# First expert's rows gathered by one-hot products on TensorE, idle products in its waits, and sums stored block by block

## The edit

The rows of expert 0 are no longer fetched and turned: 32 float32 products of h2 (128x128 each) with the one-hot matrix give them, turned, in PSUM. Their high and low parts are made in two halves. 8 idle products stand ahead of the ranks and 5 ahead of the one-hot's. The last block's h2 is scaled in two steps, on VectorE and ScalarE, and `choose(2)` moves into the wait for its norm. The gates' transposes, the row numbers of experts 0 to 3 and the eight `gate_bias` products stand between the slabs of expert 0. Each block of X is stored to `sums` by itself, ahead of load 14, 15, 16 or 17, and the loads 6 to 11 no longer wait for h2's stores and the first fetches.

```diff
--- before.py
+++ after.py
...
                     if g == 6:
                         sp.wait_ge(op_done, 2 * NB)
-                        for b in range(NB):
-                            sp.wait_ge(h2_stored[b], 16)
-                    if g == 8:
-                        sp.wait_ge(row_in, 16)
-                        sp.wait_ge(second_in, 16)
-                    if g == RING:
-                        for b in range(NB):
-                            sp.wait_ge(bias_added, 2 * NB)
-                            sp.dma_start(sums[b * P:(b + 1) * P, :], X[:, b, :]).then_inc(sums_begun, 16)
-                        sp.dma_start(sums[T:T + CAP, :], X[0:CAP, 0, :]).then_inc(sums_begun, 16)
+                    b = g - RING - 2
+                    if 0 <= b < NB:
+                        sp.wait_ge(bias_added, 2 * b + 2)
+                        sp.dma_start(sums[b * P:(b + 1) * P, :], X[:, b, :]).then_inc(sums_begun[b], 16)
+                        if b == NB - 1:
+                            sp.dma_start(sums[T:T + CAP, :], X[0:CAP, b, :]).then_inc(sums_begun[b], 16)
                     if g >= RING:
                         sp.wait_ge(slab_used, g + 1 - RING)
...
                 pool.wait_ge(h2_stored[b], 16)
-            pool.wait_ge(idx_ready, 1)
-            fetch(hrow, place_idx[0:CAP, 0:1], row_in)
+            pool.wait_ge(hrT_done, 1)
             pool.wait_ge(idx_ready, 2)
-            fetch(yrows, place_idx[0:CAP, 1:2], second_in)
+            fetch(hrow, place_idx[0:CAP, 1:2], row_in)
+            pool.wait_ge(entry_ready, 3)
+            for j in range(8):
+                enter(j)
...
+                if b == NB - 1:
+                    act.wait_ge(h2_scaled, 1)
+                    act.wait_ge(rs_x, 2 * NB)
+                    nc.scalar.activation(h2[:, b, :], h2[:, b, :], ACT.Copy, scale=rsx[:, NB + b:NB + b + 1]).then_inc(h2_ready, 1)
...
-                act.wait_ge(actrow_ready, n) if n else act.wait_ge(sums_begun, 16 * (NB + 1))
+                if n:
+                    act.wait_ge(actrow_ready, n)
+                else:
+                    act.wait_ge(sums_begun[0], 16)
+                    act.wait_ge(sums_begun[1], 16)
...
+            act.wait_ge(first_rows, 1)
+            nc.scalar.activation(ht_hi[:, 0, 0:4 * CAP], ps[:, 6, CAP:5 * CAP], ACT.Copy).then_inc(first_hi, 1)
+            w_high(3, 3)
+            act.wait_ge(hrT_done, 1)
+            nc.scalar.activation(ht_hi[:, 0, 4 * CAP:8 * CAP], ps[:, 7, CAP:5 * CAP], ACT.Copy).then_inc(hthi_ready, 1)
+            def bias_parts():
...
+                    if g == 4:
+                        bias_parts()
+                    if g >= 4:
                         w_high(g, s)
...
+            TT(h2[:, NB - 1, :], X[:, NB - 1, :], n2row[:, :], ALU.mult).then_inc(h2_scaled, 1)
+            v.wait_ge(sq_x, k + 1)
+            TS(msx[:, k:k + 1], ssx[:, k:k + 1], 1.0 / D, EPS, ALU.mult, ALU.add).then_inc(ms_x, 1)
+            choose(2)
+            v.wait_ge(sd_x, k + 1)
+            nc.vector.reciprocal(rsx[:, k:k + 1], msx[:, k:k + 1]).then_inc(rs_x, 1)
             choose(3)
...
+            v.wait_ge(first_hi, 1)
+            TT(ht_lo[:, 0, 0:4 * CAP], ps[:, 6, CAP:5 * CAP], ht_hi[:, 0, 0:4 * CAP].bitcast(f32), ALU.subtract).then_inc(first_lo, 1)
+            entries()
+            v.wait_ge(hthi_ready, 1)
+            TT(ht_lo[:, 0, 4 * CAP:8 * CAP], ps[:, 7, CAP:5 * CAP], ht_hi[:, 0, 4 * CAP:8 * CAP].bitcast(f32), ALU.subtract
+               ).then_inc(htE_ready, 1)
+            v.wait_ge(h2_stored[2], 16)
             hot(1)
-            v.wait_ge(gT_ready, 1)
-            TT(gates_st[NE:2 * NE, :], ps[NE:2 * NE, 2, :], gates_st[NE:2 * NE, :].bitcast(f32), ALU.subtract
-               ).then_inc(gTlo_ready, 1)
-            places(1, 1)
-            place_gates(1).then_inc(gates_read, 1)
-            for w in (0, 1, 2, 3, 6, 7):
-                gate_bias(w)
-            rows_low(0, 0)
-            for w in (4, 5):
-                gate_bias(w)
-            entries()
             v.wait_ge(gT_done, 1)
             for p in range(NE + 1):
...
+                    if p == 0 and s == 2:
+                        v.wait_ge(gT_ready, 1)
+                        TT(gates_st[NE:2 * NE, :], ps[NE:2 * NE, 4, :], gates_st[NE:2 * NE, :].bitcast(f32), ALU.subtract
+                           ).then_inc(gTlo_ready, 1)
+                    n = {(0, 2): 0, (0, 3): 1, (0, 5): 2, (1, 2): 3}.get((p, s))
+                    if n is not None:
+                        places(n, n)
+                        place_gates(n).then_inc(gates_read, 1)
+                    if p == 0 and s == 3:
+                        hot(2)
+                    if p == 0 and 3 <= s < 7:
+                        gate_bias(2 * s - 6)
+                        gate_bias(2 * s - 5)
+                    if p == 0 and s == 6:
...
+            def keep_warm(times):
+                for _ in range(times):
+                    MM(bank(5), w_hi[0][:, 0:P], w_hi[0][:, 0:W], start=True, stop=True)
+            pe.wait_ge(whi_ready, 1)
+            pe.wait_ge(XT_ready, 2 * NB)
+            keep_warm(8)
...
+            keep_warm(5)
             pe.wait_ge(consts, 7)
             pe.wait_ge(hot_ready, 1)
...
+            pe.wait_ge(h2_ready, NB)
+            for k in range(KD):
+                for b in range(NB):
+                    m = MM(bank(6 + k // 4, (k % 4 + 1) * CAP, CAP), h2[:, b, k * P:(k + 1) * P], first_hot[:, b, :],
+                           start=b == 0, stop=b == NB - 1)
+                if k == 3:
+                    m.then_inc(first_rows, 1)
+            m.then_inc(hrT_done, 1)
+            def turn_gates():
+                pe.wait_ge(gts_ready, 1)
+                for b in range(NB):
+                    m = TR(ps[0:3 * NE, 4, b * P:(b + 1) * P], gts[:, b, :, :].rearrange("p r e -> p (r e)"), ident[:, :])
+                m.then_inc(gT_done, 1)
...
+                    if p == 0 and s == 0:
+                        turn_gates()
+                        index(0)
+                    if p == 0 and s in (1, 4):
+                        index(1 if s == 1 else 2)
+                    if p == 0 and 2 <= s < 6:
+                        if s == 2:
+                            pe.wait_ge(gTlo_ready, 1)
+                            pe.wait_ge(b2lo_ready, 1)
+                        for w in (2 * s - 4, 2 * s - 3):
+                            if w >= 2:
+                                pe.wait_ge(bias_added, w - 1)
+                            gate_bias(w)
+                    if p == 1 and s == 0:
+                        index(3)
...
```

More of the change, by code:

```diff
@@ L46 @@
 EARLY = 4
-BIAS_BANK = [0, 1, 2, 3, 4, 5, 0, 1]
 DIST = 896
@@ L222, in build_layer @@
         list_idx = arena[:, 15360:15360 + MAX_CHUNK * NE].bitcast(u32)
+        first_hot = cut(14976, NB * CAP, NB, CAP)
         rank = cut(15616, NB * NE, NB, NE)
@@ L273, in build_layer @@
         fetches = sem("fetches")
-        y_stored, row_in, second_in = sem("y_stored"), sem("row_in"), sem("second_in")
+        y_stored, row_in = sem("y_stored"), sem("row_in")
+        first_rows, first_hi, first_lo, h2_scaled = (sem(n) for n in ("first_rows", "first_hi", "first_lo", "h2_scaled"))
         gts_ready, gT_done, gT_ready, bias_done, bias_added = (sem(n) for n in (
             "gts_ready", "gT_done", "gT_ready", "bias_done", "bias_added"))
-        n2_in, b1hi_ready, b1lo_ready, eye_ready, gate_done, gate_read, gates_read, b2hi_ready, b2lo_ready, gTlo_ready = (sem(n) for n in (
-            "n2_in", "b1hi_ready", "b1lo_ready", "eye_ready", "gate_done", "gate_read", "gates_read",
-            "b2hi_ready", "b2lo_ready", "gTlo_ready"))
+        n2_in, b1hi_ready, b1lo_ready, eye_ready, gates_read, b2hi_ready, b2lo_ready, gTlo_ready = (sem(n) for n in (
+            "n2_in", "b1hi_ready", "b1lo_ready", "eye_ready", "gates_read", "b2hi_ready", "b2lo_ready", "gTlo_ready"))
         all_stored, vacant_ready, base_in, rows_out = (sem(n) for n in ("all_stored", "vacant_ready", "base_in", "rows_out"))
-        sums_begun, table_ready = sem("sums_begun"), sem("table_ready")
+        sums_begun, table_ready = [sem(f"sums_begun{b}") for b in range(NB)], sem("table_ready")
         list_zeroed, entry_ready, entries_in, list_in, list_ready = (sem(n) for n in (
@@ L515, in _ @@
                 if p == 2:
-                    pool.wait_ge(sums_begun, 16 * (NB + 1))
+                    for b in range(NB):
+                        pool.wait_ge(sums_begun[b], 32 if b == NB - 1 else 16)
                 if p >= 2:
@@ L524, in _ @@
                 if n < NE:
-                    pool.wait_ge(hrT_done, n if p else 1)
+                    pool.wait_ge(hrT_done, n)
                     if n < EARLY:
@@ L530, in _ @@
                     fetch(hrow, place_idx[0:CAP, n:n + 1] if n < EARLY else list_idx[0:CAP, n:n + 1], row_in)
[L531 to L534, removed]
             def over_pass(n, e, at):
@@ L790, in _ @@
             w_high(2, 2)
```

(94 more changed lines are left out.)

## The computation

```python
h2 = rms_norm(x, norm2_w)                       # 512 x 1024
logits = h2 @ w_router + b_router               # 32 experts
top_val, top_idx = lax.top_k(logits, 4)
gates = softmax(top_val)
# for each expert e, on the tokens that chose it:
u = h2[tok] @ w1[e] + b1[e]                     # 1024 -> 2048
glu, lin = minimum(u[:, :1024], 7), clip(u[:, 1024:], -7, 7)
act = glu * sigmoid(1.702 * glu) * (lin + 1)
y = act @ w2[e] + b2[e]                         # 1024 -> 1024
out = x + sum over the experts of gate * y
```

## Where the time went without the edit

| what | before |
|---|---|
| time, median of 3 runs (us) | 1485.48 (1485.3 to 1485.59) |
| profiled execution: its own time, span (us) | 1485.52, 1483.8 |
| TensorE busy | 1448.0 us, 98% |
| VectorE, ScalarE, GpSimd busy | 82%, 70%, 19% |
| first product of the first slab starts (us from the span's start) | 336.38 |
| first product of the second slab starts | 341.74 |
| `turn_rows` of expert 1, after the sixth slab | 355.67 |
| products of expert 0's b1 (the end of its w1) | 361.97 |
| granted clock from 300 to 320 us; 330 to 340; 340 to 350; 350 to 360 | 1.00; 0.50; 0.97; 1.00 |
| DMA traffic from 310 to 320 us; from 384 to 437 | 1 GB/s; 383 to 388 GB/s |
| loads of a slab: median from issue to landing | 8.0 us |

### One profiled run, no edit

The page is one execution under the profiler, slowest core; times in us unless marked ns, Lnnn a source line. Parts: engine busy times, 40 slices in busy tenths (PEclk is TensorE's granted clock), DMA queues, the critical chain, the costliest instruction groups (busy, mean ns, idle before and its releaser), DMA issues. The chain is left out here.

```text
span 1483.8 us, 17112 instructions
## 1 busy us (share of the span) xinstructions
PE 1448.0 (98%) x6730; PEld 1019.3 (69%) x6731; DVE 1219.7 (82%) x996; ACT 1042.1 (70%) x837; POOL 275.3 (19%) x98
## 2 busy tenths in 40 slices
PE   7999999989999999999999999999999999999996
PEld 6777776556667666667666666666667766666764
DVE  5868856368999988888888888888888888888884
ACT  5555542226887787787878888878877877877873
POOL 0000000006522211212222122221222221222211
PEclk9999999988999999999999999999999999999998
DMA  5221024229999999999999999999999999999982
GB/s 212 86 86 57 29 103 153 103 98 372 399 392 381 386 380 372 383 381 385 381 385 373 378 380 378 384 380 386 379 381 387 380 382 374 375 386 381 377 310 85
DMA packets 93523, 459.22 MB, mean 309 GB/s; under 512 B 10060, under 2 KB 10188, under 8 KB 60640
## 3 DMA queue, kind: packets, MB, share of 16 engines
q1 hardware_dynamic: 82496, 427.19, 73.9%
q0 software_dynamic: 7840, 25.55, 7.6%
q10 hardware_dynamic: 3104, 5.36, 1.0%
HBM read 440.91 MB, written 19.43 MB: 310 GB/s over the span
## 5 line engine op out<-in xcount | busy, mean ns | idle before, releaser
L1127 DVE TENSOR_TENSOR w_lo<-ring,w_hi 128x2048 fp32r<-128x2048 f32 x384 | 869.9, 2286 | 123.6 <-PE ps L1656 84.4
L717 ACT ACTIVATE w_hi<-ring 128x2048 fp32r<-128x2048 f32 x384 | 734.3, 1921 | 187.1 <-PE ps L1656 158.6
L1649 PE MATMUL ps<-w_hi,ht_hi 128*96 128x512 f32 x1024 | 283.5, 399 | 3.0 <-issue 3.0
L1653 PE MATMUL ps<-w_hi,ht_lo 128*96 128x512 f32 x1024 | 279.3, 394 | 0.0
L1656 PE MATMUL ps<-w_lo,ht_hi 128*96 128x512 f32 x1024 | 278.4, 393 | 0.0
L472 POOL DMA_INDIRECT sums<-HT,list_row x27 | 154.9, 5738 | 450.8 <-ACT HT L785 418.6
L1653 PEld LDWEIGHTS ps<-w_hi,ht_lo 128*96 128x96 f32 x1024 | 166.2, 162 | 71.9
L1656 PEld LDWEIGHTS ps<-w_lo,ht_hi 128*96 128x96 f32 x1024 | 165.7, 162 | 71.5
L1649 PEld LDWEIGHTS ps<-w_hi,ht_hi 128*96 128x96 f32 x1024 | 161.1, 163 | 66.0 <-issue 3.5
L1665 PE MATMUL ps<-w_hi,act_hi 128*96 128x512 f32 x496 | 137.4, 399 | 0.0
L1670 PE MATMUL ps<-w_lo,act_hi 128*96 128x512 f32 x496 | 135.0, 394 | 0.0
(11 more groups left out here) (263 smaller groups left out, 1275.3 us busy)
## 6 DMA issues: line engine op xcount, KB each, us to landing
ring<-in_w SPq DMA_DIRECT2D x384, 1024.0 KB, 8.0
ring<-in_w_in SPq DMA_DIRECT2D x13, 1024.0 KB, 5.1
ring<-in_w_out SPq DMA_DIRECT2D x2, 2048.0 KB, 11.9
X<-in_x SPq DMA_DIRECT2D x4, 512.0 KB, 6.7
h_rows<-HT ACTq DMA_DIRECT2D x4, 512.0 KB, 2.7
sums<-X SPq DMA_DIRECT2D x4, 512.0 KB, 14.6
ring<-in_w_in SPq DMA_DIRECT2D x4, 256.0 KB, 5.9
n2row<-in_n2r ACTq DMA_DIRECT2D x1, 512.0 KB, 6.1
```

Of the source, the lines that this page charges most:

```text
L717: nc.scalar.activation(w_hi[g % HIGHS][:, :], slot_of(g), ACT.Copy).then_inc(whi_ready, 1)
L1127: TT(w_lo[g % LOWS][:, :], slot_of(g), w_hi[g % HIGHS][:, :].bitcast(f32), ALU.subtract).then_inc(wlo_ready, 1)
L1649: MM(ps[0:CAP, c, :], a_hi, hi[:, c * W:(c + 1) * W], start=k == 0, stop=False)
L1653: MM(ps[0:CAP, c, :], a_lo, hi[:, c * W:(c + 1) * W], start=False, stop=False)
```

## Forecast, written ahead of the run

TensorE was taken to set the pace from the first slab, 2.77 us each. The first slab's 6.8 us plus 1.8 of clock minus 4.0 given back made 4.6 us net, so 1480.9 us, range 1478.4 to 1484.2.

## Timing with the edit

About level: a run takes 0.21% less time than it did.

The changed kernel took 1482.22 us (median of 18 runs, 1481.47 to 1485.74) beside 1485.35 us for the kernel before (18 runs, 1484.15 to 1486.43). The ratio is 0.9979 with a 95% interval of 0.9973 to 0.9986: 3.1 us faster, where 4.6 were forecast; the time lies in the forecast range of 1478.4 to 1484.2. The profiled execution took 1481.62 us, with a span of 1479.9.

A forecast was written before the change was run, and what follows sets the result against it.

The forecast's parts named there:

- 1.8 for its half clock: Expert 0's first slab, run at half clock before the change: some 1.8 us lost there, expected to come back.
- The first slab would start 6.8 us earlier, at 329.6: Expert 0's first slab: one-hot ready at 321.9 us plus 7.7 us of products gives 329.6, instead of 336.4.
- forecast at 7.7 us from the router's records: Ahead of expert 0's first slab: 64 records at full clock take about 7.7 us, as sixteen router records took 1.93.
- The guess that the weights and not the columns set that price: The 32 float32 products: priced from router records because both have the same 128x128 weights, about 7.7 us.
- a forecast of 1.2: Behind the router: the last norm's steps beside the choices bring the one-hot forward by about 1.2 us.
- The idle products would keep the clock at full: TensorE's waits ahead of the first slab: idle products fill most, so full clock is expected and 1.8 us come back.
- 4.0 us would be given back between the slabs: Expert 0's slab stream: two index steps at 0.76 us, four transposes about 0.6, eight bias products about 1.9.
- Stores and VectorE's added work would not show in this stretch: Expert 0's slabs: loads 14 to 17 delayed about 2 us each, VectorE about 3.6 us per slab; little should show.
- After expert 0's w1 products all would be as before, the dip of the clock at expert 1's first slab too: Behind expert 0's w1 products: nothing moves; expert 1's first slab keeps its wait for the four banks' evacuation and clock dip.

## Afterwards

### Why the prediction was right, with one step missed

The main cause of the 3.1 us: TensorE reaches expert 0's first slab sooner, and at full clock. Expert 0's rows no longer wait for row numbers, fetch, bias products and turning. They come from 32 products that follow the one-hot at once and take 7.36 us at 2.4 GHz, and the first slab starts at 329.41 us instead of 336.38. Two parts carry this, and neither alone moved the median of its runs beyond the noise. Without the 13 idle products the change took 1484.95 us (ratio to the kernel before 0.9995, 0.9986 to 1.0005), a median between two groups: five runs from 1482.8 to 1483.8, below every run of the kernel before beside them, and five from 1486.1 to 1487.3. The idle products alone, in the kernel before, took 1486.17 us beside 1485.8. With fetch and turning kept and idle products in every wait ahead of the first slab it was 1485.34 beside 1485.86. In the traces expert 0's b1 products, the end of its w1, came 4.65 us earlier with the whole change, 2.17 earlier without the idle products (a run of the slower group, of which 0.24 was left at expert 1's b1 products), 1.42 earlier with the fetch kept and the waits filled, and 0.62 later with the 13 idle products alone, in an execution whose clock had fallen ahead of them.

How the gain splits between the shorter path and the clock is not shown. With the fetch kept and the waits filled, the first slab started 2.98 us earlier at full clock, and the loss came behind it: a wait of 1.61 us for VectorE, then a fall of the clock. Without that loss the b1 products would have come near 357.2 us (an estimate: 333.40 + 25.59 for the same stretch before - 1.8 for its half clock), about where the change has them. Nor were the earlier one-hot and the earlier loads of slabs 6 to 11 tried alone.

- *The first slab would start 6.8 us earlier, at 329.6.* Right: 329.41, 6.97 earlier. The price of the 32 products, forecast at 7.7 us from the router's records with the same 128x128 weights, was 7.36. The guess that the weights and not the columns set that price held: 115 ns a record with 96 columns, 121 with the router's 32. The one-hot came 0.9 us earlier, against a forecast of 1.2.
- *The idle products would keep the clock at full.* Right in the profiled run: the granted clock was 1.00 from 320 to 330 us, where it had been 0.50. Not always: in another execution of the same kernel the clock fell already in the router's products, the 8 idle products took 3.76 us instead of 2.09, and the first slab started at 332.17; that execution took 1485.76 us. Of 29 runs of the changed kernel in all, five took 1484.7 us or more.
- *4.0 us would be given back between the slabs.* Right: from the first slab to expert 0's b1 products 27.91 us instead of 25.59, 2.3 more, and the 1.8 us of the first slab's half clock are no longer in it, together some 4.1. The net lead at that point was 4.65 us, against the 4.6 forecast.
- *Stores and VectorE's added work would not show in this stretch.* Right: with all four stores issued together at 352 us or later the kernel took 1482.46 us, as the change; storing block by block instead of together behind all eight adds is worth nothing here. VectorE's added work showed as one wait of 0.3 us.
- *After expert 0's w1 products all would be as before, the dip of the clock at expert 1's first slab too.* This step failed, twice and in opposite directions. The dip was absent from the profiled run (from that slab's start to the index step behind it 2.82 us instead of 4.36, 1.5 won). And a new wait of 1.76 us appeared, TensorE's for the low part of expert 0's activations. With some 0.15 us in small differences, 4.27 of the 4.65 us were left. The absent dip was the exception: it was there in three of the four traces of kernels that are the same up to that place (the change a second time, the stores together, and one wait of ScalarE moved). Where it was there and the change's waits were kept, the new wait was 1.2 us, and from expert 0's to expert 1's b1 products it was 29.76 and 29.80 us against 28.44 before, some 1.3 lost. Taken from the 4.65, that leaves 3.3 us (an estimate), near the measured 3.1.

The new wait comes from the change itself. ScalarE got one more semaphore wait, for the store of block 2, just ahead of the gate function. The function's table load, which had run while the clamp (VectorE's limit on the function's input) was not yet done, then started behind the clamp, and its 1.28 us joined the path from clamp to activations. With that wait placed one instruction earlier the table load ran ahead again, TensorE's wait was gone, and the kernel took 1480.83 us (five runs from 1480.36 to 1480.86, three from 1483.84 to 1484.77). That 1480.9 had been forecast for the change is in part luck, since a median falls into one group or the other. Two traces in which the clock dipped in the same place put a number on it: from expert 0's to expert 1's b1 products 29.76 us with the late table load, 28.45 with the early one, 1.31 less. The Trainium skill, in "ScalarE: Activation LUTs", section "What ACT_TABLE_LOAD costs", gives about 1283 ns for the load itself and about 1380 ns for a drain beside it, 2.66 us for a switch. The trace agrees on the load with 1.28 us; of the drain nothing showed, as the function started 1.30 us after the load and the path grew by 1.31.

The forecast put 0.78 on a gain of over 0.2%. The measured one is 0.21%, with an interval from 0.14 to 0.27%, so the runs hardly decide that. One thing stays open: what decides in a given execution whether the clock falls in the router's products or at expert 1's first slab. The dip there was absent from one trace of the changed kernel and present in the other, and the times do not tell how often it came in the other runs.

### What to carry to other kernels

Work that must be done between two stages is priced by where it stands: the eight bias products took 3.76 us at half clock in front of the stream and about 2.0 us inside it, some 0.5 for each of four pairs. Filling TensorE's short waits paid here only where a dense stretch followed (32 products, then the slabs); where other waits followed, it paid nothing. An extra semaphore wait in front of a function that needs another table can pull the table load behind the wait for its input, as it did here; look at where the load stands, and try the new wait ahead of the instruction before. And where a kernel's times fall into groups, say of which group the profiled run is, before its trace is used to explain the median.

### What the runs showed of the hardware

- The fall of TensorE's clock is not a property of the code alone. The same wait of 2.03 us at expert 1's first slab was followed by products at full clock in one execution of the changed kernel (1.13 us for four) and at half clock in another (1.99 us). The Trainium skill, in "TensorE: Matmul & The Clock Gate", section "Part 1: The HAM clock gate (the "warmup" mystery)", says that the window in which the monitor measures is free-running and doesn't start anew with the kernel, so that the point at which the clock changes varies from run to run. The two traces agree that it varies; no run here shows the window.
- The clock also fell while TensorE was busy: in the second trace of the change its records fill 10.00 of the 10 us from 310 to 320, and the granted clock there is 0.90. The router's products of 128x32 took 2.38 us for sixteen records instead of 1.93.
- Idle products that met a clock that had already fallen delayed what stood behind them: 3.26 and 3.76 us for eight instead of 2.09.
- Four stores of 512 KB landed in 12.9 to 15.9 us when they were issued just behind four loads of 1 MB, and in 2.6 to 5.7 us when the last load had been issued some 5 us ahead of them.
